# Order of latent and context products inside the tiles of a feed-forward

**Trace summary.** How to read it: one execution, slowest core, us unless ns; L and a number is a source line. 1 busy time by engine, 2 the same in 40 slices (tenths; PEclk the granted TensorE clock), 3 DMA queues, 4 the chain that set the end, 5 groups by cost and what they waited for, 6 DMA issues and landing times.

```text
span 2437.8 us, 34490 instructions
## 1 busy us (share of the span) xinstructions
PE 2374.0 (97%) x14220; PEld 1983.3 (81%) x14220; DVE 1317.2 (54%) x2149; ACT 879.4 (36%) x1499; POOL 374.9 (15%) x301
## 2 busy tenths in 40 slices
PE   7899999999999999999999999999999999999999
PEld 6678888888887777656888887988989878887788
DVE  3775635643546776785333336375566445555433
ACT  4332111211134444444212224454445334445432
POOL 0210000000015444501000001143343410000000
PEclk9999999999999999999999999999999999999999
DMA  9834334334321111112233333212222122112223
GB/s 323 210 101 124 121 117 125 121 121 121 108 79 36 39 52 35 35 49 71 88 104 91 99 87 104 70 52 70 70 70 68 55 73 67 53 58 65 87 87 113
DMA packets 252743, 220.77 MB, mean 91 GB/s; under 512 B 7480, under 2 KB 243443, under 8 KB 252204
## 3 DMA queue, kind: packets, MB, share of 16 engines
q1 hardware_dynamic: 249072, 217.92, 29.3%
q10 hardware_dynamic: 3260, 0.58, 0.1%
q0 software_dynamic: 256, 0.07, 0.0%
HBM read 214.26 MB, written 6.29 MB: 90 GB/s over the span
## 4 chain that ended last, share of the span: by engine, by line
PE 60%; DVE 3%; ACT 2%; issue 1%; POOL 1%; DMA 1%; SPq 0%; DVEq 0%; ACTq 0%; POOLq 0%
PE two L689 11%; PE bank L1547 5%; PE bank L1356 5%; PE bank L689 4%; PE bank L1352 3%; PE bank L1333 3%; PE two L1287 3%; PE bank L1053 2%; PE bank L1528 2%; PE two L1158 2%; PE two L1567 2%; PE bank L1184 2%; PE bank L1023 1%; PE bank L1035 1%; PE two L1445 1%
## 5 line engine op out<-in xcount | busy, mean ns | idle before, releaser
L2578 DVE TENSOR_TENSOR wL<-ring,wH 128x512 fp32r<-128x512 f32 x224 | 179.5, 817 | 144.4 <-ACT wH L1842 144.3
L1833 ACT ACTIVATE wH<-ring 128x2048 fp32r<-128x2048 f32 (+1 forms) x80 | 149.2, 1865 | 265.4 <-PE bank L694 71.6
L2567 DVE TENSOR_TENSOR wL<-ring,wH 128x2048 fp32r<-128x2048 f32 (+1 forms) x80 | 179.8, 2247 | 79.5 <-ACT wH L1833 79.3
L689 PE MATMUL two<-h1H,wH 128*128 128x512 f32 x496 | 195.0, 393 | 0.0
L689 PE MATMUL two<-h1H,wL 128*128 128x512 f32 x496 | 193.1, 389 | 0.0
L689 PE MATMUL two<-h1L,wH 128*128 128x512 f32 x496 | 193.0, 389 | 0.0
L1842 ACT ACTIVATE wH<-ring 128x512 fp32r<-128x512 f32 x224 | 133.7, 623 | 57.6 <-PE bank L1333 20.5
L1912 ACT ACTIVATE gateS<-two 128x512 f32<-128x512 f32 x44 | 26.3, 598 | 320.5 <-PE bank L694 136.8
L2671 DVE SCALAR_TENSOR_TENSOR xT<-two,ada,xT 128x512 f32<-128x512 f32 (+1 forms) x48 | 30.6, 680 | 176.4 <-PE bank L694 62.5
L1356 PE MATMUL bank<-unH,wH 128*128 128x272 f32 (+1 forms) x368 | 111.2, 302 | 3.9 <-ACT cin L2103 2.2
L689 PEld LDWEIGHTS two<-h1H,wH 128*128 128x128 f32 x496 | 93.1, 188 | 20.2 <-issue 2.1
(11 more groups left out here) (650 smaller groups left out, 6938.9 us busy)
## 6 DMA issues: line engine op xcount, KB each, us to landing
ring<-in_ffn_w_in SPq DMA_DIRECT2D x88, 512.0 KB, 5.2
ring<-in_w_in SPq DMA_DIRECT2D x40, 1024.0 KB, 5.2
ring<-in_w_ada SPq DMA_DIRECT2D x32, 1024.0 KB, 5.2
ring<-in_ffn_w_out SPq DMA_DIRECT2D x16, 1024.0 KB, 5.2
early<-in_w_ada SPq DMA_DIRECT2D x12, 1024.0 KB, 12.1
ring<-in_diff_w_in SPq DMA_DIRECT2D x12, 1024.0 KB, 5.1
ring<-in_w_proj_ssd SPq DMA_DIRECT2D x8, 1024.0 KB, 5.1
ring<-in_ffn_w_out SPq DMA_DIRECT2D x8, 768.0 KB, 4.7
```

The source lines that it names most:

```text
L689: m = nc.tensor.matmul(bank[3 * s + half], w, r[:, 0:LAT], start=i == 0, stop=i == n - 1)
L1833: nc.scalar.activation(hi, raw, ACT.Copy).then_inc(w_hi, 1)
L2567: nc.vector.tensor_tensor(lo, raw, hi.bitcast(F32), ALU.subtract).then_inc(w_lo, 1)
L2578: nc.vector.tensor_tensor(lo, raw, hi.bitcast(F32), ALU.subtract).then_inc(q_lo, 1)
```

**Starting point.**

| What | Value |
|---|---|
| Median of 3 runs | 2438.05 us (2434.53 to 2441.36) |
| Span of the profiled execution | 2437.8 us; the profile gives no other time for it |
| TensorE busy | 2374.0 us (97%), 14220 matmuls, 14220 weight loads |
| VectorE, ScalarE, GpSimd busy | 1317.2, 879.4, 374.9 us |
| Mean granted TensorE clock | 0.994 of full speed |
| Data from and to HBM | 214.26 MB read, 6.29 MB written |

**Task.**

```python
def swiglu(h, w_in, w_out):
    gate, up = jnp.split(h @ w_in, 2, axis=-1)
    return (jax.nn.silu(gate) * up) @ w_out
...
x = x + g2 * swiglu(modulate(rms_norm(x, ...), sh2, sc2), ffn_w_in[i], ffn_w_out[i])
if need_ctx:          # layer 0 alone
    ctx = ctx + cg2 * swiglu(modulate(rms_norm(ctx, ...), csh2, csc2), ffn_w_in[i], ffn_w_out[i])
```

**Modification.** In `tile`, the loop over context products is drawn into the loop over latent products: for each entry of the list the latent matmul is issued, and right after it the context matmul with the same stationary part. The optional wait (`spare`) stands ahead of the whole tile instead of between the blocks. `first_unit` is not changed. Where extra is 0 (the second layer) the order of instructions is the old one.

```diff
                 n = len(parts)
+                if spare:
+                    pe.wait_ge(*spare)
                 for i, (w, r, wait) in enumerate(parts):
                     if wait is not None:
                         pe.wait_ge(*wait)
                     m = nc.tensor.matmul(bank[3 * s + half], w, r[:, 0:LAT], start=i == 0, stop=i == n - 1)
-                if spare:
-                    pe.wait_ge(*spare)
-                if extra:
-                    for i, (w, r, _) in enumerate(parts):
+                    if extra:
                         m = nc.tensor.matmul(bank[3 * s + 2][:, 256 * half:256 * half + extra], w,
                                              r[:, at:at + extra], start=i == 0, stop=i == n - 1)
                 m.then_inc(tile_done, 1)
```

**Predicted.** TensorE alone was taken to set the pace in the first feed-forward; 8.3 + 2.3 - 0.2 = 10.4 us on the 2437.8 us span gave 2448.2 us, with the median's 0.25 us 2448.4 us; range 2439 to 2454 us.

**Effect.** New time over old: 1.0038, so close to no change.

The changed kernel takes 2448.09 us (median of 6 runs, 2445.01 to 2452.52), the kernel before 2437.68 us (6 runs, 2434.53 to 2442.7). The ratio is 1.0038 with an interval of 1.0024 to 1.0052, that is 5.9 to 12.7 us slower. The six runs lie in two groups: three at 2445.0 to 2445.7 us with a mean granted clock of 0.998, among them the profiled one, and three at 2450.5 to 2452.5 us with 0.994 or 0.995, so none lies at the median itself.

A forecast was written before the change was run, and what follows sets the result against it.

The forecast's parts named there:

- the dear pairs: Latent and context products side by side in the tiles: 350.0 instead of 344.6 ns, 1536 pairs, 8.3 us more.
- the uncovered wait: Second unit's first tile: the wait for the first unit's gate loses its cover of latent work, 2.3 us more.
- A: Rival: the tiles keep 344.6 ns per pair, only the moved wait is left; 2440.1 us, no change; chance 0.18.
- B: Rival: in the tiles the context matmul's load stops binding, 340.0 ns per pair; 5.0 us less, 2433.0 us; chance 0.05.
- C: Rival: every pair in the tiles is dear, 356.0 ns; 2457.4 to 2459.1 us; chance 0.09.
- The weights: Context matmul at the second place keeps its own weight load, so nothing is saved: as many loads as matmuls.
- the clock falls behind the wait: After the pause at the second unit's first tile: 0 taken, 1.7 us more kept for the range.
- The down tile's stall: First down tile of a group: the last chunk is asked for later, so its stall goes; 0.2 us less at most.
- its 0.25 us: Median shown, 2438.05 us, lies this far above the profiled span of 2437.8 us; added to 2448.2 us.

The follow-up runs named there:

- the lag: Changed kernel's pairs, context product lagging one list entry, the tile with the wait kept as in the kernel before; 2442.98 us, stage 575.35 us.
- the shifted threes: Against the kernel before: groups of three latent, then three context products, moved by one list entry to straddle chunks; 2436.52 us, stage 568.69 us.
- pairs alone: Changed kernel, but the tile that has the wait keeps blocks with the wait between them; 2445.29 us, stage 575.61 us.
- the wait alone: Kernel before with its blocks kept, only the wait for the first unit's gate moved ahead of the tile; 2440.36 us, stage 572.62 us.

**Why the prediction was right.**

**Forecast and rivals.** 2448.4 us was forecast, 2448.09 measured, and the time lies within the range. The two mechanisms, the dear pairs and the uncovered wait, are both there, and measured apart they make up the stage's 9.5 us. That the forecast lies only 0.3 us from the median is luck: the median is the middle of 2445.68 and 2450.50 us, and the interval of the difference is 6.8 us wide. By the stage the forecast of 10.4 us was 0.9 too large. A (the tiles keep 344.6 ns) and B (340.0 ns) fall by the timeline after. C (every pair dear, 356 ns) falls by the alternation of 0.24 and 0.23 us. One of the arguments against A was misread: in the first unit VectorE and ScalarE are not less busy than in the blocks, but more, as this line of before shows beside the earlier trace rows; only DMA is busier in the blocks (0.37 for 0.00).

```profile
154.30:171.20 16.90, 16.90 (x97) 14.69 (x96) 14.70 (x27) 8.21 (x14) 0.00 (x0) 1.00 0.00 1
```

So A's case was better than the prediction made it; the tiles after decide against it.

**The price of a pair.** 350.0 ns from the first unit is 350 ns in the tiles, and the alternation of the earlier trace rows is there. The number of pairs times 5.4 was 8.3 us. The stage shows 7.4 us, 4.8 ns per pair, once the 0.2 us for hidL is set aside, and 7.2 us for the 1512 pairs alone. So the term was 0.9 us too large: the earlier trace rows are both read inside a stream, and the first start of a unit, slow in both orders, is not; with it a whole unit has 5.0 ns, and the last group of down units less.

**Its reason.** The prediction took sizes, operands and rhythm of the first unit as a whole. The runs part them: a common stationary part does not set the price (the lag), nor does the place of a group among the operands (the shifted threes), nor the pause (pairs alone); it is how many products of each size follow each other. From the Trainium skill's rule of independent ports ("TensorE: Matmul & The Clock Gate", Step-by-step: what each phase is for) the prediction drew that the order would cost nothing. The tiles after show 350 for 344.6 ns, as the first unit had. But the price comes and goes with the same 14220 loads, in groups of two and of three, so no run here shows that loads are its cause, and none tests the rule itself.

**The weights.** No load was saved: 14220 loads before and after.

**The moved wait.** 2.3 us forecast, 2.33 measured, in the change and alone. From the release (172.03 + 0.41) to the start at 172.59 it took 0.15 us, not the 0.05 of the earlier trace rows; the "few hundredths" put on top, which no row gave, made up for part of that. Whether the clock falls behind the wait was left open with 0 to 1.7 us; both ends have been seen, 1.00 in the changed kernel's profiled execution and 0.50 in that of the wait alone. The choice of 0 was a guess that its own trace spoke against. The prediction names three waits; the trace of before has seven of 2.0 to 3.3 us, and for all but the one that it went by a stretch at 0.50 begins during the wait or at most 1.6 us behind it. Two of those left out, at the waits that end at 72.13 and 93.81 us:

```profile
72.80:76.20 3.40, 3.40 (x29) 1.56 (x25) 1.12 (x2) 0.98 (x2) 0.00 (x0) 0.50 1.09 348
93.30:96.70 3.40, 2.89 (x4) 1.38 (x5) 2.69 (x3) 0.55 (x3) 0.54 (x1) 0.50 1.11 259
```

The nearest row itself, the wait of 2.25 us before the first unit, has such a stretch in five of the fourteen traces kept here. With the fall the sum would have been 2450.1 us, still in the range. Whether it fell there in the other five runs of the changed kernel was not traced.

**The down tile's stall.** 0.2 us was to go; the row is gone.

**The profiled execution and the median.** The prediction put its 0.25 us on top as if it lay around the span. The times that belong to the profiled executions of this study lie 2.1 to 2.2 us above their spans (2445.68 beside 2443.6, 2440.36 beside 2438.2). By that the profiled execution of before was near 2440 us and some 2 us above the median. It does no harm: span and 0.25 us together are the median of before, and the change belongs on top of that. (C's two times are counted from the span alone and lie 0.25 us too low for it.)

**What stays open.** Why groups of 1, 2 and 4 fall into the dear rhythm, five mostly, and 3, 6 and 24 into the cheap one. All that the timelines show of it is that 256 columns have more than one steady distance and that in pairs every second latent start is late; no run here tests a cause, and none tried pairs with the context product first. Nor is it known why the clock falls behind the pause in one run and not in another.

**What to carry to other kernels.**

Where one engine is busy throughout, read prices from start to start in a stream, and look for a place in the same trace that already has the new order: it gave the price of a pair inside a stream to a nanosecond before the change was made. For whole tiles it was too large, by 0.9 of 8.3 us, for the most part because the starts of streams are slow in either order. Before busy times of two executions are compared over a whole span, see whether the clock was the same in their other stages. Keeping a stationary part for the next matmul saves nothing while each matmul as issued brings its own load, and mixing two sizes of moving operand can cost 5 ns a pair or nothing, depending on how many of each follow each other. When a wait is moved ahead of a block that had covered it, the time to the release is no longer hidden; here all of it, 2.3 us, arrived in the stage.

**What the runs showed of the hardware.**

- A stream of matmuls with 256 moving columns into one bank has two steady distances between starts, about 114 and 118 ns, for the same instructions; where two banks alternate, 117 and 120 ns were seen. Which one it takes depends on how it is entered: 65 of 66 blocks behind a small matmul run in the quick one, 14 of 26 runs behind the products between units, and none of three straight behind latent products.
- Pairs of 512 and 256 columns cost 350 ns in groups of 1, 2 and 4, and about 344.6 ns in groups of 3 and 6; for three this holds wherever the groups lie in the list of operands.
- After a pause of 2.2 us the clock was at 1.00 in one kernel and at 0.50 for 3.4 us in another, with the same work ahead of it and a pause of the same length (2.18 and 2.17 us).
